# Third group of adaLN conditioning products computed on VectorE instead of TensorE, with four changes of order around it

**Profiler page.** How to read it: one execution, slowest core, us unless ns; L and a number is a source line. 1 busy time by engine, 2 the same in 40 slices (tenths; PEclk the granted TensorE clock), 3 DMA queues, 4 the chain that set the end, 5 groups by cost and what they waited for, 6 DMA issues and landing times.

```text
span 1299.6 us, 14781 instructions
## 1 busy us (share of the span) xinstructions
PE 1227.6 (94%) x5839; PEld 580.6 (45%) x5839; DVE 604.2 (46%) x921; ACT 376.6 (29%) x707; POOL 203.5 (16%) x192
## 2 busy tenths in 40 slices
PE   5899999999998999999999999899999899999978
PEld 2444454454454434573333433343444556444422
DVE  1348476776776322471111112857666745323213
ACT  2335576676676200110010100320115611000000
POOL 1001244444344200000000001210200300000000
PEclk9999999999998999999999999999999999999999
DMA  9334445556436483189999999966257237999997
GB/s 357 117 134 154 156 145 186 195 199 223 165 138 216 152 306 146 57 348 425 425 428 427 427 428 416 392 261 211 81 185 292 108 104 300 425 427 425 425 417 288
DMA packets 79486, 347.96 MB, mean 268 GB/s; under 512 B 9553, under 2 KB 27905, under 8 KB 62641
## 3 DMA queue, kind: packets, MB, share of 16 engines
q1 hardware_dynamic: 72667, 327.62, 64.5%
q10 hardware_dynamic: 4236, 10.41, 2.1%
q0 software_dynamic: 2512, 8.97, 1.7%
HBM read 337.81 MB, written 9.17 MB: 267 GB/s over the span
## 4 chain that ended last, share of the span: by engine, by line
PE 72%; DVE 11%; DMA 6%; ACT 4%; SPq 3%; issue 2%; ACTq 1%; POOL 1%; DVEq 0%; POOLq 0%
PE psum L1802 23%; PE psum L822 9%; PE psum L2658 7%; PE psum L833 7%; PE psum L1170 6%; SPq L1774 3%; PE psum L1886 2%; PE psum L2715 2%; DVE arena L1027 2%; PE psum L1940 2%; PE psum L342 1%; PE psum L866 1%; ACT ring L965 1%; PE psum L886 1%; DMA arena<-mod_d 1%
## 5 line engine op out<-in xcount | busy, mean ns | idle before, releaser
L1802 PE MATMUL psum<-ring,arena 128*32 128x512 f32 (+2 forms) x1328 | 306.1, 598 | 9.5 <-DMA ring<-in_moe_w_gate 4.1
L822 PE MATMUL psum<-hT,ring 128*128 128x512 f32 x384 | 169.7, 596 | 0.0
L1802 PEld LDWEIGHTS psum<-ring,arena 128*32 128x32 f32 (+2 forms) x1328 | 92.8, 125 | 171.3 <-issue 158.9
L2658 PE MATMUL psum<-ring,hT 128*128 128x512 f32 x320 | 141.8, 602 | 0.0
L1170 PE MATMUL psum<-ring 128*128 128x512 f32 x256 | 112.1, 594 | 4.1 <-DVE X L1230 2.9
L833 PE MATMUL psum<-hT,ring 128*128 128x512 f32 x256 | 112.6, 593 | 0.0
L822 PEld LDWEIGHTS psum<-hT,ring 128*128 128x128 f32 x384 | 71.3, 190 | 85.3 <-issue 85.3
L2658 PEld LDWEIGHTS psum<-ring,hT 128*128 128x128 f32 x320 | 61.0, 193 | 75.7 <-issue 75.7
L1027 DVE SCALAR_TENSOR_TENSOR arena<-arena,X 128x512 f32<-128x512 f32 x96 | 92.8, 967 | 3.4
L1802 PE MATMUL psum<-spare,arena 128*64 128x512 f32 (+1 forms) x192 | 85.0, 594 | 0.0
L1802 PE MATMUL psum<-arena 128*32 128x512 f32 (+1 forms) x264 | 84.8, 593 | 0.0
(11 more groups left out here) (368 smaller groups left out, 1668.6 us busy)
## 6 DMA issues: line engine op xcount, KB each, us to landing
ring<-in_moe_w_up SPq DMA_DIRECT2D x20, 2048.0 KB, 15.9
ring<-in_moe_w_down SPq DMA_DIRECT2D x20, 2048.0 KB, 19.6
ring<-in_moe_w_gate SPq DMA_DIRECT2D x19, 2048.0 KB, 15.8
arena<-in_ada_w SPq DMA_DIRECT2D x36, 512.0 KB, 5.2
ring<-in_ssd_w_in SPq DMA_DIRECT2D x16, 1024.0 KB, 7.4
ring<-acs_d SPq DMA_DIRECT2D x16, 1024.0 KB, 6.0
spare<-in_ada_w SPq DMA_DIRECT2D x16, 1024.0 KB, 5.0
arena<-in_moe_w_gate SPq DMA_DIRECT2D x6, 2048.0 KB, 16.5
```

The costliest lines, as they stand in the source:

```text
L822: mm = pe.matmul(psum[:, bank, :], w_[:, k, c0:c0 + P], hT[:, k, :], start=(k == 0), stop=(k == KD - 1))
L1802: mm = pe.matmul(psum[rows, dst, :], lhsT[:, k, rows], weight(s_, a, k, part), start=(k == 0), stop=(k == a - 1))
L2658: mm = pe.matmul(psum[:, 4 + m_ % 2, :], hT[:, k, t * P:(t + 1) * P], slot(qkv_slot[n], KD)[:, k, :], start=(k == 0), stop=(k == KD - 1))
```

**Old kernel.**

| | before |
|---|---|
| median of 3 runs | 1300.3 us (1299.25 to 1301.22) |
| profiled execution, its own time / its span | 1301.31 us / 1299.6 us |
| TensorE (PE) busy | 1227.6 us, 94% |
| VectorE (DVE) / ScalarE (ACT) busy | 604.2 us, 46% / 376.6 us, 29% |
| conditioning matmuls in the loop (L342) | eight records, 0.99 to 1.00 us a piece |
| 200 to 430 us: PE / DVE / ACT busy | 224.42 / 164.40 / 160.45 us |
| PE's longest wait in the loop (L843, at 415.35 us, for ACT L939) | 5.6 us |
| DVE idle before the last gate (L1072, at 446.18 us) | 11.06 us |
| 430 to 450 and 450 to 560 us: PE busy | 18.32 and 106.96 us |
| PE's wait for the second added tile (L1170 for L1230) | 2.9 us |
| DMA share 448 to 472 us (six windows of 4 us) | 1.01 to 1.05 |
| 560 to 800 us: PE busy / DMA share | 235.06 us / 0.99 |
| PE's wait at the attention entry (L2444, at 830.76 us) | 2.52 us |

**Reference program.**

```python
for i in range(2):
    mod_l = silu(c) @ ada_w[i] + ada_b[i]          # latent:  6 vectors of 1024
    mod_c = silu(c_ctx) @ ada_w[i] + ada_b[i]      # context: the same weights
    sh1, sc1, g1, sh2, sc2, g2 = split(mod_l, 6)   # and csh1 ... cg2 from mod_c
    h = rmsnorm(x, norm1_g[i]) * (1 + sc1) + sh1
    y = ssd_mixer(h) if i == 0 else diff_attn_mixer(h)
    x = x + g1 * y
    x = x + g2 * grouped_moe(rmsnorm(x, norm2_g[i]) * (1 + sc2) + sh2)

# end of ssd_mixer: both streams, 512 tokens
y = rmsnorm(y * silu(z), norm_g) @ w_out           # 2048 -> 1024
```

**Modification.** Group 3 is taken out of the loop's TensorE work; `ada_turn` now gives one piece a turn. Its eight pieces are multiplied and added on VectorE for both streams (16 operations of 128 x 2048): pieces 0 and 1 before the last gate, 2 to 5 before the first output tile is scaled, 6 and 7 behind tiles 1 and 2. Two groups of four matmuls sum over partitions ahead of tile 4. Beside it: the output weights' first half is loaded two turns' places earlier, and half of the first output tile is done one turn earlier; `norm.prepare` moves behind the third tile; the first expert loads move behind the store of group 3; at the attention entry a multiply and an add of VectorE are split around other work, and the transposes of the second token tile move into the first QKV tile.

```diff
-        PIECES, WALKED = 3 * KD, 3
-        ADA_COPY = {5: 1, 10: 2, 15: 3}
+        PIECES, WALKED = 2 * KD, 2
+        ADA_COPY = {7: 1, 15: 2}
...
         def ada_turn(do, eng, p, i, n):
-            if n == 2 or (n == 1 and i % 2) or p >= PIECES:
+            if n or p >= PIECES:
                 return p
...
                 p = ada_turn(ada_piece_sync, sp, p, i, 1)
+                if i == NT - 3:
+                    wout_load(sp, 4, 0, 0, xb_mm, NSEQ)
+                    for p_ in range(2):
+                        mid_piece_sync(sp, p_)
                 if i + 2 < NT:
                     decay_rows_sync(sp, i + 2)
                 p = ada_turn(ada_piece_sync, sp, p, i, 2)
-                if i == NT - 2:
-                    wout_load(sp, 4, 0, 0, xb_mm, NSEQ)
             wout_load(sp, 5, 1, 0, z_mm, NT)
+            for p in range(2, 4):
+                mid_piece_sync(sp, p)
...
                 if i + 2 < NT:
                     project(pe, BCN + i + 2)
+                elif i + 1 < NT:
+                    wout_first(pe, 0, KD)
...
-                    wout_first(pe, 0, NT - 2)
+                    wout_first(pe, KD, NT - 2)
...
                     decay_vector(v, step, i + 1)
+            for p in range(2):
+                mid_piece_vector(v, p)
             gated_vector(v, step, NT - 1)
...
                 if n == TT:
+                    mid_sum_tensor(pe)
                     moe0.columns_tensor(pe)
...
             v.tensor_scalar(ss[:, 0:TT], psum[:, 3, 0:TT], 1.0 / INNER, EPS, ALU.mult, ALU.add).then_inc(y_scale, 1)
-            moe0.norm.prepare(v, step)
+            for p in range(2, 6):
+                mid_piece_vector(v, p)
             v.wait_ge(y_scale, Y_RSTD)
             v.wait_ge(gate_in, 32)
             v.wait_ge(x_back, 32)
...
+                if n in (1, 2):
+                    mid_piece_vector(v, 5 + n)
+                if n == TT - 2:
+                    moe0.norm.prepare(v, step)
                 if n == TT - 1:
                     moe0.columns_vector(v, step)
+                    mid_copy_vector(v)
...
                 norm_b_scale(v, 0)
-                step(moe0.sum_vector(v, step, 2))
+                moe0.sum_first(v, step, 2)
                 norm_b_out(v, 0, 1)
                 norm_b_scale(v, 1)
+                step(moe0.sum_second(v, 2))
                 moe0.add_vector(v, step, 2)
...
+        def mid_piece_sync(sp, p):
+            if p >= 2:
+                sp.wait_ge(ada_used, PIECES + 2 * p - 2)
+            sp.dma_start(late_buf(p), ada_w[1, p * P:(p + 1) * P, 0:2 * D]).then_inc(ada_in[p % 2], 16)
+
+        def mid_piece_vector(v, p):
+            if p == 0:
+                v.wait_ge(z_mm, NT)
+                v.wait_ge(csil_ready, 4)
+            v.wait_ge(ada_in[p % 2], 32 * (PIECES // 2) + 16 * (p // 2) + 16)
+            for cd in range(2):
+                col, n = c_keep[:, cd, p:p + 1], PIECES + 2 * p + cd
+                if p == 0:
+                    v.tensor_scalar(mid_acc[cd], late_buf(p), col, None, ALU.mult).then_inc(ada_used, 1)
+                else:
+                    v.wait_ge(ada_used, n - 1)
+                    v.scalar_tensor_tensor(out=mid_acc[cd], in0=late_buf(p), scalar=col, in1=mid_acc[cd], op0=ALU.mult,
+                                           op1=ALU.add).then_inc(ada_used, 1)
+
+        def mid_sum_tensor(pe):
+            pe.wait_ge(ada_used, PIECES + 2 * KD)
+            for cd, bank in ((0, 6), (1, 1)):
+                for j in range(4):
+                    m = pe.matmul(psum[32 * j:32 * j + 32, bank, :], small[:, 16:17].broadcast_to([P, 32]), mid_acc[cd][:, j * NB:(j + 1) * NB],
+                                  start=True, stop=True)
+            m.then_inc(ada_done, 1)
+
+        def mid_copy_vector(v):
+            v.wait_ge(ada_done, 2)
+            v.wait_ge(adab_in, 16 + 64 * MIDDLE)
+            for cd, bank in ((0, 6), (1, 1)):
+                v.tensor_tensor(out=mid_mod[cd], in0=psum[:, bank, :], in1=mid_bias, op=ALU.add).then_inc(ada_copied, 1)
...
         def att_sync(sp):
+            for j in range(2):
+                sp.wait_ge(moe0.row_stored[j], moe0.end["rows"][j])
...
                 for k in range(KD):
+                    if m_ == 0 and k == KD // 2:
+                        norm_b_tensor(pe, 1)
...
         def _(sp):
...
             moe0.router_load(sp)
+            ada_bias_sync(sp, MIDDLE)
             att_small_sync(sp)
+            for p in range(4, KD):
+                mid_piece_sync(sp, p)
+            mid_store_sync(sp)
+            stored = [(moe0.row_stored[j], 16 * (TT // 2)) for j in range(2)]
+            moe0.sync_first(sp, 0, ([(ada_used, BEFORE_LATE)], [(wo_mm, TT)], [], [(wo_mm, 2 * TT)], [], [(wo_mm, 2 * TT + 1)], []))
+            moe0.sync_first(sp, SLOTS + 1, ([moe0.scored()], stored + [(moe0.s["h_T_mm"], 2)]))
+            sp.wait_ge(mod_out, 32 * MIDDLE)
             mod_b_sync(sp)
-            stored = [(moe0.row_stored[j], 16 * (TT // 2)) for j in range(2)]
-            moe0.sync_first(sp, 0, ([], [(wo_mm, TT)], [], [(wo_mm, 2 * TT)], [], [(wo_mm, 2 * TT + 1)], []))
-            moe0.sync_first(sp, SLOTS + 1, ([moe0.scored()], stored + [(moe0.s["h_T_mm"], 2)]))
...
-            for n in range(LT):
-                norm_b_tensor(pe, n)
+            norm_b_tensor(pe, 0)
             att_tensor(pe)
```

More of the change, by code:

```diff
@@ L116, in backbone @@
         spare = sb("spare", [P, SLOT])
-        small = sb("small", [P, 32])
-        c_keep = small[:, 24:32]
+        small = sb("small", [P, 40])
+        c_keep = small[:, 24:40].rearrange("p (c k) -> p c k", c=2)
         psum = es.enter_context(nc.psum_tensor("psum", [P, 8, NB], F32))
@@ L277, in setup_scalar @@
                 act.activation(c_sil[:, :, cond], cols[:, at:at + KD], ACT.Silu).then_inc(csil_ready, 1)
-            act.activation(c_keep, cols[:, CC0:CC0 + KD], ACT.Silu).then_inc(csil_ready, 1)
+            for cond, at in ((0, CC0 + 8), (1, CC0)):
+                act.activation(c_keep[:, cond, :], cols[:, at:at + KD], ACT.Silu).then_inc(csil_ready, 1)
         def ada_first_sync(sp):
@@ L295, in ada_bias_sync @@
             for j in range(4):
-                sp.dma_start((ada_bias[q - 1] if q <= WALKED else late_bias)[32 * j:32 * j + 32, :],
+                sp.dma_start((ada_bias[q - 1] if q <= WALKED else mid_bias if q == MIDDLE else late_bias)[32 * j:32 * j + 32, :],
                              rows_[q:q + 1, j * NB:(j + 1) * NB].broadcast_to([32, NB])).then_inc(adab_in, 16)
@@ L1176, in wout_first @@
             pe.wait_ge(xb_copied, NSEQ)
-            for kk in range(2):
-                wait_full(pe, 4 + kk, 1)
-                wout_part(pe, 0, max(k0, kk * KD), min(k1, kk * KD + KD))
+            wait_full(pe, 4 + k0 // KD, 1)
+            wout_part(pe, 0, k0, k1)
         def wout_tensor(pe):
@@ L2290, in sum_vector, with sum_first, sum_second @@
             def sum_vector(self, v, step, m):
+                self.sum_first(v, step, m)
+                return self.sum_second(v, m)
+            def sum_first(self, v, step, m):
+                n = self.back_order[m]
+                v.wait_ge(self.back_in[m], self.at["back_in"] + 32)
+                step(v.tensor_scalar(self.cg[2 * m], self.cg[2 * m], self.w[:, 0, n:n + 1], None, ALU.mult))
+            def sum_second(self, v, m):
                 n = self.back_order[m]
                 c0, c1 = self.cg[2 * m], self.cg[2 * m + 1]
-                v.wait_ge(self.back_in[m], self.at["back_in"] + 32)
-                step(v.tensor_scalar(c0, c0, self.w[:, 0, n:n + 1], None, ALU.mult))
                 return v.scalar_tensor_tensor(out=c0, in0=c1, scalar=self.w[:, 1, n:n + 1], in1=c0, op0=ALU.mult, op1=ALU.add)
@@ L2507, in backbone, with mid_store_sync @@
         late_acc = Xflat[:, 0:2 * D]
-        LATE = 2 * KD
+        LATE, MIDDLE = 2 * KD, WALKED + 1
+        BEFORE_LATE = PIECES + 2 * KD
+        mid_acc = [hflat[:, 2 * D * cd:2 * D * (cd + 1)] for cd in range(2)]
+        mid_bias, mid_mod = carve(arena, 12288, NB), [carve(arena, 12288 + NB * (cd + 1), NB) for cd in range(2)]
+        def mid_piece_sync(sp, p):
[27 more added lines that the diff above has]
+                v.tensor_tensor(out=mid_mod[cd], in0=psum[:, bank, :], in1=mid_bias, op=ALU.add).then_inc(ada_copied, 1)
+        def mid_store_sync(sp):
+            for cd in range(2):
+                sp.wait_ge(ada_copied, MIDDLE + 1 + cd)
+                sp.dma_start(mod_d[MIDDLE, cd, :].rearrange("(j n) -> j n", j=4), mid_mod[cd][0:97:32, :]).then_inc(mod_out, 16)
         def late_buf(p):
@@ L2514, in late_piece_sync @@
         def late_piece_sync(sp, p):
-            q, k = WALKED + 1 + p // KD, p % KD
+            q, k = MIDDLE + 1 + p // KD, p % KD
             if p >= 2:
-                sp.wait_ge(ada_used, PIECES + p - 1)
+                sp.wait_ge(ada_used, BEFORE_LATE + p - 1)
```

(43 more changed lines are left out.)

**Predicted.** VectorE's late pieces before TensorE's fourth projection tile were to swallow the loop's gain: 1300.3 + 11.5 (wait) + 2.5 (sum over partitions) - 2.5 (attention entry) = 1311.8, lowered to 1310.5 us for a slightly sooner landing; range 1300 to 1317.

**Effect.** The kernel now needs 0.95% more time.

| | before | after |
|---|---|---|
| median | 1299.8 us (4 runs) | 1313.6 us (1311.3 to 1314.9, 4 runs) |
| ratio to before, 95% interval | | 1.0095 [1.0075, 1.0114] |
| profiled execution, span | 1299.6 us | 1312.3 us |
| the loop's end: last gate on VectorE starts | 446.18 us | 437.32 us |
| output projection: fourth tile starts on TensorE | 481.67 us | 490.23 us |

The change made the kernel 13.8 us slower. The loop's end comes 8.9 us earlier than before, the fifth output tile 13.2 us later; from there on the distance stays between 12 and 15 us.

A forecast was written before the change was run, and what follows sets the result against it.

The forecast's parts named there:

- The loop gives no 8 us: 16-turn SSD loop: removing eight 1.0 us TensorE pieces gains about 0.2 us for each of seven pairs, 1.4 us.
- The loop's tail: Loop's end: half of the first projection tile fills TensorE's 5.6 us wait, one piece goes; tail ends about 5 us earlier.
- The landing: Output projection: pieces 4 and 5 issued at 475 to 477 us, landing at 481 and 483; fourth tile at about 493.5.
- The step that failed: Output projection: 11.5 us for the fourth tile's later start plus 2.5 us for the sum over partitions; no longer tile counted.
- The sum over partitions: Output projection on TensorE: two added groups of four matmuls cost about 2.5 us with the switch.
- The attention entry: Entry to attention: TensorE's 2.5 us wait is covered, VectorE scales the second tile 1.3 us sooner; minus 2 to 3 us.
- The way to the other side: Output projection: pieces land by 470 us, TensorE never waits, all gains are kept, 1291 us; faster given 0.2.

The follow-up runs named there:

- the run with the 68 dummies: Changed kernel with 68 dummy matmuls (about 16 us) on TensorE in its wait before the fourth tile, results unused; 1313.8 us, ratio 1.0103.

**Why the prediction was right: the late pieces on VectorE, and where its sizes were off.**

**The main cause.** The kernel became 13.8 us slower (ratio 1.0095 [1.0075, 1.0114]) because two of the moved pieces, 4 and 5, are loaded last in their stage and stand on VectorE ahead of the first two output tiles. They landed at 478 us, the two tiles were added at 490.2 us, and TensorE stood idle for 17.0 us before its fourth tile, against 2.9 us in the kernel before. With only the order of the loads changed, these two ahead of the norm, router and attention parameters, the wait fell to 3.75 us and the kernel took 1299.2 us. With the loads left as they were and VectorE scaling the first two tiles ahead of these pieces it took 1297.4 us.

**The loop gives no 8 us.** TensorE was busy for the whole of 200 to 400 us in the kernel before. The prediction took it as only just the limit: two turns of 39.31 us against 39.12 us for a cycle that ScalarE and VectorE close by themselves, so 1.4 us from seven pairs of turns instead of eight times 1.0. That held in kind. The turns now take 19.55 us. Twelve of them gained 2.1 us, because before they took 19.73 us on average, more than the pair that was read, and 2.0 us more had come up ahead of those, nearly all in one turn (22.7 us before, 20.9 us after). With the matmuls of the conditioning pieces left in the loop cut from 512 to 32 columns the turn stayed at 19.55 us.

**The loop's tail.** Five us were expected from half of the first output tile in TensorE's idle hole, and 4.8 us came (from the last decay product, 4.1 us earlier than before, to the last gate, 8.9 us earlier). With the loop's own gain 6.4 us were reckoned for the last gate. One wait was not seen: the second half of the output weights is issued only after the last projection (at 420.1 us), and TensorE, which used to cover that load with the first half's work, stood idle for 3.25 us up to 428.15 us. The DMA share fell from 1.04 to 0.04 by then, so the load had landed. The wait cost nothing here, because the later one swallowed it; in the kernel before with only the moves at the loop's end and at the attention entry, such a wait was 2.4 us.

**The landing.** Pieces 4 and 5 were put at 481 and 483 us, by the last parameter issues and DMA engines that were full; piece 4 was there at 478. The fourth tile was put at 493.5 us and began at 490.23. The earlier end of the loop let the whole queue start sooner than reckoned (the load of the context tokens was issued at 438.6 instead of 447.2 us), so this step was 3 us too late. Two small slips stand beside it: 493.5 less the old 481.6 are 11.9 and not 11.5 us, and the DMA engines, called full up to 474 us, had a share of 1.03 up to 472 and 0.79 behind it. The trace shows the loads held back in the queue: the issue of the 8 KB router bias took 9.5 us while the DMA engines were full, and the pieces behind it were issued from 471 us. The Trainium skill, page "DMA: Bandwidth & Descriptors", section "Two DMAs through the same engine are not ordered", says that within one queue of one DMA engine descriptors start in order. The traces fit this, as the same pieces landed at 461 us once they were issued from 445 us, but the order inside one DMA engine is not what they show.

**The step that failed: a term was missing.** The sum took the fourth tile at its old length of 14.0 us, as if a long wait left TensorE as fast as before. The tile took 16.8 us. TensorE had been idle from 473 us, the granted clock fell to 0.50 (1.2 GHz) and was full again only after about 496 us, 6 us into the tile. The Trainium skill, page "TensorE: Matmul & The Clock Gate", section "Part 1: The HAM clock gate", puts it as "the default state is throttled, and activity releases the throttle"; the trace agrees with both halves. With 88 dummy matmuls in the wait, the same tile took 13.9 us although VectorE worked beside it all the time. These 2.8 us made up for most of the earlier start, and the errors nearly cancelled by luck: 14.0 us were reckoned up to the fifth tile (11.5 for the start, 2.5 for the sum), 13.2 us came (8.6, 2.8 and 1.9).

**The sum over partitions** was put at 2.5 us and took 1.9.

**The attention entry.** Two to three us were expected to be gained. The stretch from the first transposes to the last fell from 19.9 to 17.4 us, by 2.5 us. But most of that was lost just ahead of it: between 801.6 us before (814.1 after) and the first transposes the changed kernel fell 2.1 us further behind. Of these, 1.7 us are eight matmuls behind a wait of 3.7 us, at a granted clock of 0.58 from 830 to 832 us; four of them took 3.3 us instead of 1.95. The wait itself was there before (3.8 us), at full clock. Over both stretches the gain is 0.4 us, and this too the sum lacked: the profiled execution ends 12.7 us later, and the median is 13.8 us higher, where the sum had 11.5 us. Whether the work moved at the entry brings that loss about is not shown; in six traces of kernels with it these four matmuls took 2.8 to 3.7 us.

**The way to the other side** had both its condition and its price wrong. It said that with pieces landing by 470 us TensorE would never wait and the kernel would take 1291 us. By the prediction's own prices 9.4 us for two pieces and 3 us for two tiles follow such a landing, so the fourth tile could begin at 482 us and not before. With piece 4 at 461 us TensorE still waited: it was ready at 469.2 us, VectorE needed 9.1 us for the two pieces and 3 us for the two tiles, and the tile began at 472.9. The kernel took 1299.2 us, with 3.75 us of waiting there, 2.5 us more before the sum for pieces 6 and 7, and a lowered clock behind both. With group 3 left on TensorE, and only the moves at the loop's end and at the attention entry made, the kernel took 1296.2 us beside 1301.2. So no kernel tried here shows a gain from moving group 3 itself: the two with pieces 4 and 5 loaded or used in a better order, at 1299.2 and 1297.4 us, come out no lower. Both orders together were not tried, nor was the later `norm.prepare` without the move of group 3.

**What to carry to other kernels.**

Before work is moved into another engine's gap, ask what ended that gap: a 25 us hole of VectorE that ends with a DMA landing is no room for work that needs a later load of the same queue. Place the loads of moved work by when it is used, and put results that the busy engine waits for ahead of work that nobody waits for. And in a loop where one engine is busy all the time, look for a cycle over the other engines with nearly the same period: it caps what can be gained by relieving the first.

**What the runs showed of the hardware.**

A wait of TensorE can cost more than its length, and its length alone does not tell how much. Behind an idle time of 2.9 us in the kernel before the fourth tile took its 14.0 us. Behind 3.75 and 5.8 us it took 15.5 to 15.7 us, and behind 17.0 us 16.8 us; a fifth tile behind 4.5 us took 15.7 us. In the run with the early loads 2.5 us of idle time stood before the sum, which took 3.6 us instead of 1.9, at a granted clock of 0.55 to 0.60. But four matmuls ahead of the attention stage took 1.95 us behind 3.8 us of idle time in the kernel before, and 3.3 us behind 3.7 us in the changed one. And tiles two and three, behind the same two short waits of 1.3 and 0.6 us in both kernels, took 27.7 us before and 30.2 us after:

```profile
451.08 27.71 PE L1170 MATMUL psum<-ring 128*128 128x512 f32 x64
```

```profile
443.04 30.19 PE L1179 MATMUL psum<-ring 128*128 128x512 f32 x64
```

The granted clock was 1.00 from 448 to 456 us before, and 0.50 from 442 to 448 us after. These 2.5 us cost nothing, as the 17.0 us of waiting followed, and in the run with the 68 dummies, which come later, the same 64 matmuls took 27.71 us again, with the same work on VectorE beside them. What decides which wait is followed by a slow clock these runs do not show.

In the run with the early loads the clock before the fourth tile was still 1.00 in the wait itself (471 to 473 us), and 0.50 from 475 to 477 us, when the tile had been running for 2 us:

```profile
471.00:473.00 2.00, 0.06 (x1) 0.06 (x1) 1.75 (x3) 0.00 (x0) 0.00 (x0) 1.00 0.48 148
473.00:475.00 2.00, 2.00 (x4) 0.95 (x5) 0.00 (x0) 0.00 (x0) 0.00 (x0) 0.78 0.46 90
475.00:477.00 2.00, 2.00 (x3) 0.68 (x2) 0.00 (x0) 0.00 (x0) 0.00 (x0) 0.50 0.80 203
477.00:479.00 2.00, 2.00 (x5) 0.91 (x4) 0.00 (x0) 0.00 (x0) 0.00 (x0) 0.87 0.99 402
```

So where a slow clock shows in the middle of work, look at the wait ahead of it. In the changed kernel, with the wait before the fourth tile filled by 88 dummy matmuls, the clock stayed at 1.00 and the tile took 13.9 us.
